# Where the result rows of two token tiles are fetched and summed at the end of a hybrid block

**Profiler page.** One profiled execution on the slowest core, in us unless ns is written; L12 is line 12 of the kernel. 1 busy time (PEld: TensorE's weight loads), 2 busy tenths in 40 slices (PEclk: granted clock), 3 DMA queues, 4 the chain that ended last, 5 costly groups with the idle time before them and its releaser, 6 DMA issues.

```text
span 1295.0 us, 16970 instructions
## 1 busy us (share of the span) xinstructions
PE 1126.2 (87%) x7261; PEld 592.3 (46%) x7261; DVE 395.1 (31%) x659; ACT 221.2 (17%) x446; POOL 162.7 (13%) x211
## 2 busy tenths in 40 slices
PE   6999999999997887989889993998878777877895
PEld 4543344644555555979745452333333333333332
DVE  3344427243005444345523336011111110111116
ACT  4011214220003553333301110000000000000003
POOL 2100001050102443314100001010000000000000
PEclk8899999699997998999999995999999999999999
DMA  9912535315705000000082617899999999999995
GB/s 363 335 66 97 197 106 184 130 44 188 221 27 140 1 1 25 4 3 4 3 295 74 269 59 278 366 427 428 429 431 431 428 430 429 429 430 428 425 385 229
DMA packets 61590, 299.05 MB, mean 231 GB/s; under 512 B 8802, under 2 KB 15300, under 8 KB 48201
## 3 DMA queue, kind: packets, MB, share of 16 engines
q1 hardware_dynamic: 52298, 278.02, 53.8%
q0 software_dynamic: 6912, 15.74, 3.2%
q10 hardware_dynamic: 2304, 4.20, 0.8%
HBM read 284.61 MB, written 20.46 MB: 236 GB/s over the span
## 4 chain that ended last, share of the span: by engine, by line
PE 25%; DMA 19%; DVE 3%; issue 2%; ACT 1%; DVEq 0%; ACTq 0%; POOLq 0%
DMA ring<-in_moe_w_down_dram 10%; PE ps L2462 10%; DMA ring<-in_moe_w_gate_dram 8%; PE ps L2485 4%; PE ps L2354 4%; PE ps L2403 4%; DMA uT<-y_dram 1%; PE ps L2445 1%; DVE zrT L2209 1%; PE ps L2370 1%; DMA y_dram<-zrT,y_at 1%; DVE h L2262 0%; DMA zrT<-u_dram,slots 0%; DVE uT L2311 0%; PE ps L2342 0%
## 5 line engine op out<-in xcount | busy, mean ns | idle before, releaser
L2462 PE MATMUL ps<-ring,zrT 128*64 128x512 f32 x704 | 207.8, 634 | 38.5 <-issue 18.2
L899 PE MATMUL ps<-ring,uT 128*128 128x512 f32 x384 | 169.9, 600 | 0.6 <-PE ps L830 0.6
L2462 PEld LDWEIGHTS ps<-ring,zrT 128*64 128x64 f32 x704 | 69.8, 146 | 138.6 <-issue 138.6
L890 PE MATMUL ps<-uT,ring 128*128 128x512 f32 x256 | 114.8, 607 | 2.1 <-DVE uT L623 1.4
L899 PEld LDWEIGHTS ps<-ring,uT 128*128 128x128 f32 x384 | 72.6, 192 | 92.4 <-issue 92.4
L2226 DVE TENSOR_TENSOR zrT<-ps,mod 128x512 f32<-128x512 f32 x32 | 22.1, 692 | 260.4 <-PE ps L2485 260.2
L2485 PE MATMUL ps<-ring,hdT 128*64 128x512 f32 x352 | 78.2, 595 | 17.6 <-DMA ring<-in_moe_w_down_dram 13.9
L2462 PE MATMUL ps<-uT,zrT 128*64 128x512 f32 x160 | 75.6, 628 | 6.9 <-issue 6.9
L2013 ACT ACTIVATE zrT<-ps 128x512 f32<-128x512 f32 x16 | 9.6, 597 | 412.6 <-PE ps L2462 412.6
L890 PEld LDWEIGHTS ps<-uT,ring 128*128 128x128 f32 x256 | 48.9, 194 | 67.3 <-issue 66.2
L1941 POOL DMA_INDIRECT y_dram<-zrT,y_at x15 | 15.3, 1020 | 418.0 <-DVE zrT L2226 418.0
(11 more groups left out here) (406 smaller groups left out, 1494.4 us busy)
## 6 DMA issues: line engine op xcount, KB each, us to landing
ring<-in_moe_w_gate_dram SPq DMA_DIRECT2D x22, 2048.0 KB, 32.9
ring<-in_moe_w_up_dram SPq DMA_DIRECT2D x20, 2048.0 KB, 33.5
ring<-in_moe_w_down_dram SPq DMA_DIRECT2D x18, 2048.0 KB, 33.8
ring<-in_w_in_dram SPq DMA_DIRECT2D x8, 2048.0 KB, 14.3
ring<-in_w_ada_dram SPq DMA_DIRECT2D x8, 2048.0 KB, 9.5
mod<-in_moe_w_down_dram SPq DMA_DIRECT2D x5, 2048.0 KB, 37.5
mg<-in_moe_w_down_dram SPq DMA_DIRECT2D x5, 2048.0 KB, 32.9
uT<-in_moe_w_up_dram SPq DMA_DIRECT2D x5, 2048.0 KB, 37.3
```

Source lines behind the costliest of these rows:

```text
L890: ins = pe.matmul(ps[:, n % 4, :], slot(name, KD, w)[:, k, c0:c0 + P], uT[:, k, :], start=(k == 0), stop=(k == KD - 1))
L899: ins = pe.matmul(ps[:, n % 4, :], uT[:, k, P * i:P * i + P], w, start=(k == 0), stop=(k == KD - 1))
L2462: ins = pe.matmul(ps[HALF * r:HALF * r + HALF, "gu".index(kind), :], xgT[:, b % 2, k, HALF * r:HALF * r + HALF], w[r][:, k, :], start=(k = ...
```

**Starting point.**

| what | before |
|---|---|
| median of three runs, us | 1297.78 |
| the profiled execution's own time, us | 1296.97 |
| its span in the profile, us | 1295.0 |
| TensorE (PE) busy over the span | 87% |
| VectorE (DVE) busy over the span | 31% |
| DMA engines, mean rate over the span | 231 GB/s |
| last scatter to `y_dram`: issued at, us to landing | 1257.41, 6.57 |
| last VectorE instruction starts at, us | 1290.77 |

**Task.**

```python
def expert_block(args):
    xblk, e = args
    hid = jax.nn.silu(xblk @ w_gate[e]) * (xblk @ w_up[e])
    return hid @ w_down[e]

yb = lax.map(expert_block, (xb, blk_exp)).reshape(P, D)
y = jax.ops.segment_sum(yb * buf_w[:, None], buf_tok, num_segments=N + 1)[:N]
...
h = h + gt2 * hier_moe(u2, ...)
return rmsnorm(h, norm_final_g)
```

**Patch.** On SyncE, the wait for the scatters and the fetches of tiles 0 and 1 (four of 512 KB) now stand between the first and the second halves of the last down weights; the fetches of tiles 2 and 3 follow the second halves. On VectorE the sum of tile 1 stands ahead of the eviction of the last half product, and the sum of tile 2 is the first thing behind it.

```diff
+                def fetched(tiles):
+
+                    for i in tiles:
+                        for j in range(2):
+                            sp.dma_start(ya[2 * i + j], y_rows[i, j]).then_inc(f_in[2 * i + j], 16)
+
                 for kind, b in late_units:
                     for c in range(2):
+                        if (kind, b, c) == ("d", NPAIR - 1, 1):
+                            for q_ in range(2):
+                                sp.wait_ge(y_st[q_], 16 * (NPAIR // 2 - q_))
+                                s_, turns = place_of("g", NPAIR - 1, q_)
+                                sp.wait_ge(unit_free[s_], turns + 1 + fills[s_])
+                            fetched((0, 1))
                         for half in range(2):
...
-                for q_ in range(2):
-                    sp.wait_ge(y_st[q_], 16 * (NPAIR // 2 - q_))
-                    s_, turns = place_of("g", NPAIR - 1, q_)
-                    sp.wait_ge(unit_free[s_], turns + 1 + fills[s_])
-                for i in range(NT):
-                    for j in range(2):
-                        sp.dma_start(ya[2 * i + j], y_rows[i, j]).then_inc(f_in[2 * i + j], 16)
+                fetched((2, 3))
...
                 finish(NPAIR - 1, 0)
                 summed(0)
+                summed(1)
                 finish(NPAIR - 1, 1)
...
-                summed(1)
+                summed(2)
                 whole(0)
-                summed(2)
                 whole(1)
                 for i in range(2, NT):
                     normed(i - 2)
```

**Predicted.** The prediction took the end of the expert stage to run through the weight stream, TensorE's last down product, then VectorE and ScalarE. It summed 1297.8 + 5 (fetches) - 1 (earlier scatter) = 1301.8 us, range 1298.6 to 1305.0 us.

**Effect.** Slower: a run takes 0.68% more time than it did.

The changed kernel took 1306.36 us (median of five, 1304.25 to 1307.17), the kernel before 1297.78 us: a ratio of 1.0068 with a 95% interval of 1.0051 to 1.0084, so it is slower by 8.8 us, 6.6 to 10.9 us by the interval. The range of the prediction ended at 1305.0 us.

The account below looks back on a forecast made before the run.

Parts of the forecast that it names:

- The price of the fetches: Ahead of the second halves of the last down weights: four fetches, 2.1 MB, take 5.2 to 5.7 us; weights about 5 us later.
- the DMA engines were full throughout: At the end of the expert stage: DMA engines full throughout, at 402 and then 371 GB/s, some engines later than others.
- The scatter would land 1 us earlier with less traffic beside it: Last scatter of pair 14: without the weights beside it, it may land earlier; 1 us taken off.
- The wait for the scatter: On the queue before the second halves: scatter lands near 1264, weights next behind the fetches arrive near 1275.6; no separate term.
- TensorE's last 3.65 us would only be shifted: Last down product: its 3.65 us and the last eviction move by the same amount as the weights, about 5 us.
- Nothing is given back behind the eviction: VectorE no longer sums tile 1 there, 2.6 us, but the first full addition still comes 3.88 us after eviction starts; counted nothing.
- The strongest way to a faster kernel: Scatter 3 us earlier, weights near 1271, tile 1's sum brings 2.6 us: about 1295.5 us; faster by over 0.2% had chance 0.06.

**Why the prediction was right in direction and wrong in size.**

**The main cause.** The change puts four fetches of 512 KB ahead of the second halves of the last down weights, on a queue whose DMA engines are the limit at that point, and TensorE's last half product waits for those weights. In the profiled executions the product started 19.88 us after the issue of the last scatter instead of 13.22. With four fetches of other rows in front but no wait for the scatter it started at 18.56 us and the kernel took 1303.61 us; with SyncE's wait for the scatter moved ahead of the weights and nothing else changed it started at 14.66 us and the kernel took 1298.65 us, the same as before within the interval (a ratio of 0.9990 to 1.0011). So 5.2 to 5.3 us of the 6.66 are the fetches, and the other 1.3 to 1.4 us came with the wait. The second part of the loss is the product itself: at a lower granted clock it took 6.49 us instead of 3.65.

**The price of the fetches: right.** The prediction had the weights come later by the transfer time of the four fetches (2.1 MB, 5.2 to 5.7 us at the measured rates), and took about 5. The runs show 5.34 us (18.56 - 13.22) without the wait and 5.22 (19.88 - 14.66) with it. Its reading that the DMA engines were full throughout was too wide: in the kernel before they moved 209 GB/s from 1264.00 to 1265.00, between stretches at 402 and 371. That gap does not enter the price. The Trainium skill, page "DMA: Bandwidth & Descriptors", section "Queues, rings and completion order", says that on each DMA engine descriptors are consumed in the order of the ring; the trace of the changed kernel agrees: VectorE began on the fourth block fetched in front at 1275.27 without a wait, and TensorE on the weights behind it at 1276.87.

**The scatter would land 1 us earlier with less traffic beside it: wrong.** It took 6.57 us from issue to landing in both kernels, although the DMA engines moved 402 GB/s beside it before and 154 after. Leaving the subtraction of 1 us out puts the predicted sum at 1302.8 us.

**The wait for the scatter: not priced.** The prediction let the weights follow right behind the fetches once the scatter had landed. In fact the fetches and the weights have first to be issued (the four fetches and two weight pieces took from 1263.57 to 1266.80), and the DMA engines had stood partly idle before. The product came later by 1.44 us with the wait alone (0.51 of it from a scatter that took 7.08 us in that execution) and by 1.32 us (19.88 - 18.56) between the kernels with the fetches in front; in the time of the kernel with the wait alone it can't be told from zero. The Trainium skill, page "DMA: Bandwidth & Descriptors", section "Anatomy of one DMA — SWDGE (gpsimd) path", says that a wait on a semaphore happens on the issuing sequencer before dispatch and not on the DMA engines. This trace fits that, for SyncE's queue: one wait for a small scatter held back weights that had nothing to do with it: it issued nothing from 1245.70 to 1263.57.

**TensorE's last 3.65 us would only be shifted: wrong, and this is the largest single miss.** The product took 6.49 us, 2.84 more, at a mean granted clock of 0.56 (0.50, that is 1.2 GHz, through most of it), after 6.20 us of idle time. With four fetches of other rows in front and no wait it took 5.88 us, and with the queue's part of the change alone 5.35 us. The Trainium skill, page "TensorE: Matmul & The Clock Gate", Part 1, says that "the default state is throttled, and activity releases the throttle"; this trace agrees, with 0.50 after the gap and 1.00 from 1284.00 to 1287.00.

That the clock is what makes the product slow is shown. Its time multiplied by the mean granted clock over it is the same everywhere: 6.49 x 0.56, 5.88 x 0.62 and 5.35 x 0.68 all give 3.63 to 3.65 us, and at 1.00 it took 3.65. DMA traffic beside it is not the cause: it took 3.65 us beside 416 GB/s in the kernel before, and 5.88 us beside 53 GB/s with other rows fetched in front. What makes the clock fall is not settled. With six products that nobody reads put into the gap, which left 2.16 us of it, the clock fell; with the wait alone and a gap of 2.75 us it didn't. Thirteen such products right up to the half product held the clock at 1.00, but ended some 6 us after the weights had come (1308.13 us), and six didn't hold it (1307.17 us), so no run won the 2.84 us back.

**Nothing is given back behind the eviction: right.** Taking tile 1's sum, 2.6 us, off the end bought nothing. From the start of the last eviction to the last VectorE instruction it is 16.15 us in both kernels. The sum of one tile, two instructions, stands between that eviction and the first full addition in either order; ScalarE's work, with a table load of 1.28 us each for the square and the root, starts from that addition, and VectorE now waits 3.03 us for them instead of 0.40. The change without VectorE's new order took 1305.64 us, a ratio of 1.0067 against 1.0068 for the whole.

**The strongest way to a faster kernel** had the scatter landing 3 us earlier, so that the weights came as early as before, and the removed sum bringing 2.6 us. Neither took place.

**The sum as measured**, from the scatter's issue to the eviction: 6.66 us of later weights, and 2.73 us from the start of the product to the eviction (6.72 us instead of 3.99; 2.84 of the product itself, less a short wait behind a sum that is gone). The scatter was issued 0.42 us earlier in this execution; 6.66 + 2.73 - 0.42 = 8.97 us, of the 9.0 by which the span grew. The prediction had 4 us (5 for the fetches, less 1 for the scatter) in the place of the 6.66, and nothing in the place of the 2.73.

**What to carry to other kernels.**

On a queue whose DMA engines are full, what is put in front of a load that the critical engine waits for costs its own transfer time: price it from bytes and the rate in that window, and only then ask what the earlier arrival buys. Before moving work off the end, look whose chain the end is. When VectorE waits for ScalarE at the first hand-over, fewer VectorE instructions ahead of it only lengthen that wait. When a change opens a gap ahead of TensorE work on the critical path, add a slow-clock case to the range: here, behind gaps of 2.16 to 7.93 us, it cost 1.7 to 2.8 us for a product of 3.65 in four kernels, and nothing in one with a gap of 2.75 us.

**What the runs showed that I had not expected.**

- An indirect scatter of 128 rows of 4 KB to memory took 6.57 us from issue to landing with the DMA engines at 402 GB/s beside it and also with them at 154. Over all eight profiled executions it took 6.5 to 7.2 us; the two longest were 7.2 us with the engines full (other rows fetched in front) and 7.08 us with the queue waiting (the wait alone).
- Issuing the last of two weight loads of 1 MB by 1265.91 instead of 1257.57, with the DMA engines down at 34 to 89 GB/s just before, changed the time by a ratio of 1.0001 (0.9990 to 1.0011): TensorE could then begin on them 6.4 instead of 13.1 us after the last was issued.
- TensorE's clock fell after a gap of 2.16 us in one execution (six products of no use ahead of it) and not after 2.75 us in another (the wait alone). The half product ahead of this one had the same gap, about 2.7 us with four short transposes in it, in every kernel; it took 3.65 us in six of the eight profiled executions and 5.35 us in two (the changed kernel, at a mean granted clock of 0.68, and the one with 13 products of no use, which stand behind that half product).
